# mLSTM gates: a head's two rows spread by products in two row groups, head by head between tiles of the values

### What does this kernel compute?

```python
def mlstm_mixer(h, w_in, b_gate, head_gain, w_out):
    proj = h @ w_in
    q, k, v, o, gates = jnp.split(proj, [qk, 2 * qk, 2 * qk + D_MODEL, 2 * qk + 2 * D_MODEL], axis=-1)
    gates = ML_GATE_CAP * jnp.tanh((gates + b_gate) / ML_GATE_CAP)
    ig = gates[..., :H]
    lf = jax.nn.log_sigmoid(gates[..., H:])
    ...
        b = jnp.cumsum(lfb, axis=-1)
        log_d = jnp.where(causal, b[..., :, None] - b[..., None, :] + igb[..., None, :], -jnp.inf)
        m_t = jnp.maximum(jnp.max(log_d, axis=-1), m_inter)
        d = jnp.exp(log_d - m_t[..., None])
        s = jnp.einsum('bhtd,bhsd->bhts', qb, kb) * d
        ...
        h_out = num / jnp.maximum(jnp.abs(den), jnp.exp(-m_t))[..., None]
```

### What was edited?

The function that spread all heads becomes one for one head, and is called at four places: after the last half of unit 5, after both halves of unit 6, and after the first half of unit 7. The turned rows come first and use bank 2. The second row of a head, which ScalarE leaves in partitions 32 to 35, is spread by a selector in the same partitions; the selector's constant has the pattern there as well. VectorE and ScalarE follow head by head.

```diff
-    put("sel", np.arange(ML_H * P)[None, :] // P == s)
+    put("sel", (np.arange(ML_H * P)[None, :] // P == s) | (np.arange(ML_H * P)[None, :] // P == s - 32))
...
+        floor_rows = rows[32:36, 3, 0:S]
...
-                        ins.then_inc(*unit_done.up())
-                        if 4 * g + j in between:
-                            between[4 * g + j]()
+                            if kk:
+                                ins.then_inc(*unit_done.up())
+                            if (4 * g + j, kk) in between:
+                                between[4 * g + j, kk]()
...
-                def broadcasts():
-
-                    for h in range(ML_H):
-                        sel = sel_all[0:4, h * P:(h + 1) * P]
-                        b = 2 * (h % 2)
-                        for bank, row in ((b, w1), (b + 1, w2)):
-                            if h == 0:
-                                pe.wait_ge(*(ml_gate_v.at(7) if bank == 0 else ml_gate_s.at(7)))
-                            await_empty([bank])
-                            pe.matmul(ps[:, bank, :], sel, row, start=True, stop=True).then_inc(*full[bank].up())
-                            holds(("ml_bc", h, bank % 2), [bank], full[bank].now())
-                    await_empty([0])
-                    for b in range(4):
-                        ins = pe.transpose(ps[:, 0, 4 * b:4 * b + 4], rows[0:4, 0, b * P:(b + 1) * P], ident[0:4, 0:4])
-                    ins.then_inc(*full[0].up())
-                    holds("ml_uT", [0], full[0].now())
-
-                by_token("ml_v", u_tok, 4, [(5, broadcasts)])
+                def broadcast(h):
+
+                    if h == 0:
+                        pe.wait_ge(*ml_gate_v.at(7))
+                        await_empty([2])
+                        for b in range(4):
+                            ins = pe.transpose(ps[:, 2, 4 * b:4 * b + 4], rows[0:4, 0, b * P:(b + 1) * P], ident[0:4, 0:4])
+                        ins.then_inc(*full[2].up())
+                        holds("ml_uT", [2], full[2].now())
+                    cols = slice(h * P, (h + 1) * P)
+                    b = 2 * (h % 2)
+                    for bank, sel, row in ((b, sel_all[0:4, cols], w1), (b + 1, sel_all[32:36, cols], floor_rows)):
+                        if h == 0 and bank == 1:
+                            pe.wait_ge(*ml_gate_s.at(7))
+                        await_empty([bank])
+                        pe.matmul(ps[:, bank, :], sel, row, start=True, stop=True).then_inc(*full[bank].up())
+                        holds(("ml_bc", h, bank % 2), [bank], full[bank].now())
+
+
+                by_token("ml_v", u_tok, 4, [((5 + (h + 1) // 2, (h + 1) % 2), lambda h=h: broadcast(h)) for h in range(ML_H)])
...
-                        act.activation(w2, w2, ACT.Exp, scale=-1.0).then_inc(*ml_gate_s.up())
+                        act.activation(floor_rows, w2, ACT.Exp, scale=-1.0).then_inc(*ml_gate_s.up())
...
-                        decays(0)
-                        decays(1)
+                            if h:
+                                hi_to(UNIT["ml_v"] + LEAD + 7 + (h == 3))
+                            if h >= 2:
+                                decays(h - 2)
...
+                        dve.wait_ge(*ready_at["ml_uT"])
+                        dve.tensor_copy(uT[:, :, :], ps[:, 2, 0:16].rearrange("p (b h) -> p b h", h=4)).then_inc(*emptied_by["ml_uT"])
+                        dve.wait_ge(*emptied_at["ml_uT"])
                         for h in range(ML_H):
                             dve.wait_ge(*ready_at["ml_bc", h, 0])
                             dve.tensor_copy(M_bc[:, h, :], ps[:, banks_at["ml_bc", h, 0][0], :]).then_inc(*emptied_by["ml_bc", h, 0])
-                        dve.wait_ge(*ready_at["ml_uT"])
-                        dve.tensor_copy(uT[:, :, :], ps[:, 0, 0:16].rearrange("p (b h) -> p b h", h=4)).then_inc(*emptied_by["ml_uT"])
-                        dve.wait_ge(*emptied_at["ml_uT"])
-                        dve.wait_ge(*emptied_at["ml_bc", 2, 0])
-                        dve.wait_ge(*emptied_at["ml_bc", 3, 0])
-                        arguments(0)
-                        arguments(1)
+                            if h < 2:
+                                dve.wait_ge(*emptied_at["ml_bc", h, 0])
+                                arguments(h)
```

More of the change, by code:

```diff
@@ L639, in x_mean @@
                     mean(("x", 3 * l + 1), acc, ONE, 6)
-                by_token(f"xa_v{l}", m_tok, 2, [(3, x_mean)])
+                by_token(f"xa_v{l}", m_tok, 2, [((3, 1), x_mean)])
                 pe.wait_ge(*u_lo_at.at(step(3 * l + 1, 7)))
@@ L786, in first_scores @@
                     z(0, 0)
-                by_token("sb_v", u_tok, 4, [(3, first_scores)], lambda g, b: 4 - g + b)
+                by_token("sb_v", u_tok, 4, [((3, 1), first_scores)], lambda g, b: 4 - g + b)
                 sums(0, 0)
```

### Where does the old version spend its time?

The page is one execution under the profiler, slowest core; times in us unless marked ns, Lnnn a source line. Parts: engine busy times, 40 slices in busy tenths (PEclk is TensorE's granted clock), DMA queues, the critical chain, the costliest instruction groups (busy, mean ns, idle before and its releaser), DMA issues.

```text
span 2485.6 us, 31067 instructions
## 1 busy us (share of the span) xinstructions
PE 2391.0 (96%) x12860; PEld 2016.2 (81%) x12860; DVE 1016.8 (41%) x1529; ACT 877.7 (35%) x1275; POOL 1072.2 (43%) x811
## 2 busy tenths in 40 slices
PE   7999999999999999999999999998899999999997
PEld 6766877788888887778778888888898998899886
DVE  3236713622210623757236222105574445754403
ACT  4324523422222424755234222224244233322321
POOL 6422743344455442028433444553344443544452
PEclk9999999999999998999999999998899999999999
DMA  4211421223233221014212223332211222322232
GB/s 156 85 59 56 140 93 51 77 95 100 94 102 102 86 93 51 1 60 145 84 52 85 93 93 96 100 101 85 69 35 60 85 94 62 101 95 94 95 107 70
DMA packets 64012, 211.40 MB, mean 85 GB/s; under 512 B 8832, under 2 KB 13056, under 8 KB 63872
## 3 DMA queue, kind: packets, MB, share of 16 engines
q1 hardware_dynamic: 59120, 206.00, 25.4%
q10 hardware_dynamic: 4752, 3.42, 0.5%
HBM read 207.29 MB, written 2.10 MB: 84 GB/s over the span
## 4 chain that ended last, share of the span: by engine, by line
PE 84%; DVE 11%; ACT 3%; issue 2%; DMA 1%; ACTq 0%; POOL 0%; SPq 0%; DVEq 0%
PE ps L406 67%; PE ps L512 5%; DVE u_lo L1492 2%; DVE x L1507 2%; PE ps L734 1%; PE ps L829 1%; PE ps L750 1%; PE ps L755 1%; DVE arena L1505 1%; DMA w_land<-in_units 1%; PE ps L670 1%; PE ps L778 1%; PE ps L863 1%; PE ps L650 1%; DVE acc L1543 1%
## 5 line engine op out<-in xcount | busy, mean ns | idle before, releaser
L2133 POOL TENSOR_TENSOR w_lo<-w_land,w_hi 128x512 fp32r<-128x512 f32 x768 | 1027.2, 1363 | 1321.5 <-ACT w_hi L959 1320.9
L406 PE MATMUL ps<-u_hi,w_hi 128*128 128x512 f32 (+3 forms) x2560 | 826.3, 349 | 40.8 <-DVE u_lo L1492 21.5
L406 PE MATMUL ps<-u_lo,w_hi 128*128 128x512 f32 (+3 forms) x2560 | 819.8, 347 | 0.0
L406 PE MATMUL ps<-u_hi,w_lo 128*128 128x512 f32 (+3 forms) x2560 | 816.5, 345 | 0.0
L406 PEld LDWEIGHTS ps<-u_hi,w_hi 128*128 128x128 f32 x2560 | 460.6, 191 | 116.3 <-DVE u_lo L1492 27.4
L959 ACT ACTIVATE w_hi<-w_land 128x1024 fp32r<-128x1024 f32 x384 | 400.9, 1050 | 337.7 <-DMA w_land<-in_units 330.4
L406 PEld LDWEIGHTS ps<-u_lo,w_hi 128*128 128x128 f32 x2560 | 458.0, 190 | 61.9 <-issue 1.4
L406 PEld LDWEIGHTS ps<-u_hi,w_lo 128*128 128x128 f32 x2560 | 458.8, 191 | 60.3
L406 PE MATMUL ps<-hid_hi,w_hi 128*128 128x512 f32 (+1 forms) x594 | 220.2, 371 | 0.0
L406 PE MATMUL ps<-hid_lo,w_hi 128*128 128x512 f32 (+1 forms) x594 | 219.7, 370 | 0.0
L406 PE MATMUL ps<-hid_hi,w_lo 128*128 128x512 f32 (+1 forms) x594 | 219.4, 369 | 0.0
(11 more groups left out here) (305 smaller groups left out, 2829.0 us busy)
## 6 DMA issues: line engine op xcount, KB each, us to landing
w_land<-in_units SPq DMA_DIRECT2D x384, 512.0 KB, 3.3
x<-in_xT SPq DMA_DIRECT2D x4, 528.0 KB, 7.7
arena<-in_memT ACTq DMA_DIRECT2D x2, 1024.0 KB, 5.5
outT<-x SPq DMA_DIRECT2D x16, 128.0 KB, 1.7
arena<-in_masks ACTq DMA_DIRECT2D x1, 448.0 KB, 3.4
arena<-in_consts ACTq DMA_DIRECT2D x1, 296.0 KB, 3.8
consts<-in_consts SPq DMA_DIRECT2D x1, 256.0 KB, 7.7
arena<-in_consts ACTq DMA_DIRECT2D x1, 256.0 KB
```

Of the source, the lines that this page charges most:

```text
L406: ins = pe.matmul(ps[:, bank, at:at + c1 - c0], w, rhs(k, c0, c1)[which], start=first and h == 0, stop=last and h == 2)
L2133: pool.tensor_tensor(w_lo[:, u % LAND, half], w_land[:, u % LAND, half], w_hi[:, u % RING, half].bitcast(F32), ALU.subtract).then_inc(*uni ...
```

### What were the times without the change?

| What | us |
|---|---|
| Time before, median of 3 (2480.78 to 2485.1) | 2484.34 |
| The profiled execution's own time | 2486.96 |
| Its span | 2485.6 |
| TensorE busy, of the span | 2391.0 (96%) |
| VectorE, ScalarE, GpSimd busy | 1016.8, 877.7, 1072.2 |

### What happened to the run time?

Change in run time: -0.43%.

| What | us |
|---|---|
| Time before, median of 7 runs (2479.81 to 2492.87) | 2485.1 |
| Time after, median of 7 runs (2469.23 to 2479.08) | 2475.79 |
| Ratio, with its 95% interval | 0.9957 (0.9938 to 0.9976) |
| Profiled execution after, its span | 2470.55, 2469.2 |
| In the trace: earlier copy of the last values' tokens on VectorE | 7.05 (170.76 to 163.71) |

The kernel is faster by 0.43%, with an interval from 0.24 to 0.62%; this ratio is estimated from all runs and is not the quotient of the two medians, which would be 0.9963. The two spans differ by 16.4 us, and only 7.05 us of that stand in the stretch that the change touches; the two repeats among the experiments deal with the rest.

What follows compares the result with a forecast made beforehand. The prediction took TensorE to bound this stretch: 12.2 us for block and slow tail, less 6.8 us afterwards (6.2 for pairs, 0.6 for gates), saves 5.4 us. It forecast 2479.0 us, range 2475.5 to 2482.5.

Steps and rivals of the forecast that it cites:

- What the old block cost: On TensorE, the block of spreads at 9.84 us plus 2.4 us for slow value matmuls behind it: 12.2 us.
- Half of a pair overlaps, so each of the four places costs 1.55 us: On TensorE, a pair of spreads takes 1.3 us by partial overlap, plus 0.25 us for switches: 4 x 1.55 = 6.2 us.
- The turned gates at 0.6 us: On TensorE, the turned gates add 0.6 us to the four pairs' 6.2 us.
- The sum: TensorE's cost after the change is 6.8 us against 12.2 us before, a saving of 5.4 us.
- The forecast's other case, full overlap at about 7 us: If a pair's two spreads on TensorE overlap fully, the saving is about 7 us.
- Twelve full matmuls between the pairs keep the clock up: On TensorE, each pair stands between stretches of twelve full value matmuls (2.8 us), so the clock was expected to stay up.
- the case without overlap: If a pair's two spreads on TensorE do not overlap, the saving is 3.7 us.
- The other engines keep ahead of the last values: Copies, arguments and exponentials run ahead of the values' end; only the last exponential comes near, by some tenths.
- The saving reaches the end: What follows the values is TensorE's chain, so the 5.4 us saving should reach the kernel's end.
- The way to a slower kernel: TensorE's form switches cost over 1 us each way, clock falls over four half units: about 2487 us; slower given 0.03.

Runs made afterwards that it cites:

- the two repeats: No edit: the changed kernel timed and traced again, 2477.07 us, ratio 0.9969; the kernel before likewise, 2484.89 us, ratio 0.9997.

### Why the forecast had the way right and the size too small

**The main cause.** The changed kernel is faster because a head's two rows are spread side by side in two row groups of the array (the operands in partitions 0 to 3 and 32 to 35). With that alone, all in one block, the eight products and the turned gates (the small products that turn the gates' rows into columns) hold TensorE for 4.40 us instead of 9.84 us (9.33 us in a second trace), the stretch from the last value matmul ahead of the spreads to the copy of the last values' tokens is 4.98 us shorter, and the kernel takes 2477.2 us against 2484.1 us (ratio 0.9974, 0.9957 to 0.9990). Spreading head by head as well makes the stretch another 1.97 us shorter, 6.95 us in all: its short pairs between full matmuls leave no low clock (1.00 from 147 to 162 us), while the one block has a slow tail that costs 2.8 us. These 1.97 us are read from the traces; the timed ratios, 0.9974 and 0.9969, do not tell the two kernels apart. The placing without the overlap gains nothing: there the clock fell behind three of the four pairs, the stretch was 1.07 us longer, and the timed ratio was 1.0001.

- *What the old block cost: right.* The forecast put the block of spreads and the slow matmuls behind it at 12.2 us. A second trace of the kernel before has the same sum, and the whole stretch agrees within 0.04 us.
- *Half of a pair overlaps, so each of the four places costs 1.55 us: this is the step that failed.* The forecast let only the second half of one product meet the first half of the other, 1.3 us for the pair, and allowed 0.25 us for the switches of the array's form, for which it had no row. Both products run whole beside each other: the copies of their results start 0.04 us apart (0.86 us in one row group), and a place costs 1.26 us, of which the pair takes 1.06 us and the switches some 0.1 us on either side. That is 1.2 us less over four places. The attention's products in two column groups, from which the forecast took the partial overlap, already pointed this way: they took 2.37 us where one after the other would take about 4.3 us, which is near the half.
- *The turned gates at 0.6 us: too large.* From the last value matmul ahead of the gates to the first one behind gates and pair the changed kernel takes 1.62 us (146.88 to 148.50), where the next place takes 1.39 us (151.17 to 152.56). The gates add 0.2 us, 0.4 us less than forecast.
- *The sum.* 6.8 us were forecast for what the pairs, their switches and the gates still cost, and 4 x 1.26 + 0.2 = 5.3 us were measured. The stretch is 6.95 us shorter and not 5.4 us; this term of the sum is what missed. The forecast's other case, full overlap at about 7 us, is what the trace shows.
- *Twelve full matmuls between the pairs keep the clock up: true of the changed kernel, false as a reason, so that it came true is luck.* The same order with both products in one row group had pairs of 1.9 us instead of 1.06 us and lost the clock three times. So the forecast's gain of 3.7 us for the case without overlap was wrong as well: the trace has a loss of 1.07 us, as the low clock cost some 4.6 us, an estimate from the lengths of the pairs. The Trainium skill, "TensorE: Matmul & The Clock Gate", What's actually happening, says that the clock follows how busy the engine has been and has two levels. The two levels agree with these traces (0.23 and 0.43 us for a value matmul); but the profile shows the engine as busy for all 10.00 us from 147 to 157 us in the kernel before, and the granted clock fell to 0.74 in them, so a product of four rows counts as busy in the profile and yet did not hold the clock. The f32 form alone is not the reason: the first scores of the changed kernel, f32 products of 128 rows and also of two records each, run for 4.48 us behind the values at 1.00. What it is about the four-row products stays open.
- *The other engines keep ahead of the last values: right.* In the changed kernel ScalarE ended the second exponential at 163.45 us and waited 0.25 us for the last values before it copied their tokens at 163.71 us.
- *The saving reaches the end: as far as can be seen, less some tenths.* In both traces of the change the clock is at 0.66 between 190 and 195 us, where the kernel before has 1.00; the last sums of the heads begin 6.6 us earlier, where the copy of the last values' tokens began 7.05 us earlier.
- *The way to a slower kernel, switches of over a microsecond each way and a clock that falls all the same: did not happen.* The switches cost 0.1 us each way, and the clock did not fall in this stretch.

The medians of the first comparison differ by 9.3 us, and its ratio of 0.9957 stands for 10.7 us. Both are larger than the 6.95 us of the stretch, but the interval of the ratio holds them (they are a ratio of 0.9972), and so does that of twelve more runs of the changed kernel (0.9969, medians 7.0 us apart). The same changed kernel took 2305.5 us in one trace and 2317.1 us in another from the copy to the end, at mean clocks of 0.988 and 0.982, so the 9.3 us behind the stretch by which the first two traces differ need no cause in the change. Whether the change moves the later stages by one or two microseconds beyond the tenths in the heads stays open: the scatter is larger.

### What carries over to other kernels?

Products with few rows in the middle of a busy TensorE can cost twice, as the four-row ones did here: their own time, and the clock of what stands behind them. Put those that are independent into different row groups first, which needs the operands in other partitions, and only then place them apart; apart but serial they can lose the clock at several places, three of four here. Read a gain of a few microseconds from the stretch in the trace, with a second trace of each kernel, before the difference of two spans is explained.

### What did the hardware show that was not expected?

- With both products of a head in one row group, head by head, a single pair of 1.9 us was followed by the low clock at three of the four places: the values behind the first pair go from 0.23 to 0.43 us each at 149.95 us, 3.0 us after the pair began, and are back at 0.23 us behind the next pair (155.32 us). In the kernel before, with all pairs in one run, the low clock came between the third and the fourth copy of VectorE (151.89 and 155.21 us), after some 5 us of the block.
- The profile shows each spread as two records. In the changed kernel both products' first records begin together, at 151.50 us, and so do their second ones, at 152.03 us; a window of 0.05 us behind the start of a pair holds two of its records, and one in the kernel with one row group (a pair that starts at 153.41 us). And a record of the spreads begins at 147.35 us, ahead of the last turned gate at 147.41 us, which stands before it in the program; the second trace of the changed kernel has the same order (146.78 and 146.84 us).
